# S5 output products in four parts among wide products, the opening's S5 exponential between additions of squares, and products of a constant tile

### What does this kernel compute?

```python
def reference(x, c, ada_w, ...):
    c_act = jax.nn.silu(c)
    mod = (c_act @ ada_w[l] + ada_b[l])[:, None, :]
    sh1, sc1, gt1, sh2, sc2, gt2 = jnp.split(mod, 6, axis=-1)
    h = rms_norm(x, norm1_g[l]) * (1.0 + sc1) + sh1          # x: 1024 tokens x 1024
    proj = h @ w_in[l]
    gq, gk, gv, gr, glr, su, dq, dk, dv, gates = jnp.split(proj, split_pts, axis=-1)
    o_a = gla_mixer(gq, gk, gv, gr, glr, ...)                 # 4 heads, chunks of 64
    o_b = s5_mixer(su, ...)                                   # below
    o_c = diff_attention(dq, dk, dv, ...)                     # 4 heads
    merged = sum of sigmoid(gate) * (branch output @ w_branch)
    x = x + gt1 * (merged @ w_out[l])
    h = rms_norm(x, norm2_g[l]) * (1.0 + sc2) + sh2
    x = x + gt2 * conv_gated_mlp(h, ffn_w_up, ffn_conv_w, ffn_conv_b, ffn_w_down)

def s5_mixer(u, lam_re, lam_im, b_re, b_im, c_re, c_im, d_skip, log_dt, glu_w, glu_b):
    dt = jnp.exp(log_dt)[:, None]
    lam_bar = jnp.exp(lam * dt)                               # complex, 32 groups x 64 states
    b_bar = ((lam_bar - 1.0) / lam)[..., None] * b
    bu = jnp.einsum('bsgh,gph->bsgp', ug, b_bar)
    xs = associative scan of x[t] = lam_bar * x[t-1] + bu[t]
    y = jnp.einsum('bsgp,ghp->bsgh', xs, c).real + d_skip * u
    g = jax.nn.gelu(y)
    return g * jax.nn.sigmoid(g @ glu_w + glu_b)
```

### What was edited?

- The 48 products of `outputs(q)` become four parts of 12 (one pair of groups each in each part), put between k blocks of the windows dk 0, dk 2 and dv 3, and before the gates 13 to 16. The tile Y 3 moves from pA/pB to pX, and the steps PT 3, K 3 and V 3 go before gates 2, 3 and 8.
- `keep_clock(dst, n)` is new on TensorE: n products of a constant 128x128 tile by itself into a PSUM tile that nobody reads: 14 after the sums of squares, 8 after k block 0 of the opening, 12 before the up projection.
- The opening's exponential of the S5 growth on VectorE is cut in three (reduce, series, scale) and put between the additions of squares. The low part of h block 0 is computed ahead of modulation 1, the third low weight after the normalisation of block 1; `s5_ratio` and `s5_input_scale` go ahead of the split of g_lr; w_lr is loaded ahead of x.
- Loads and reductions of ada rows come earlier, the tables of the last S5 quarter move from behind the weights of head 3 to ahead of its score maxima.

```diff
--- before.py
+++ after.py
@@ -105,8 +105,9 @@
 
 
 AFTER_DK = {0: [], 1: [("V", 1)], 2: [], 3: [("V", 2)]}
-AFTER_DV = {0: [("PT", 1), ("K", 1)], 1: [("Y", 1)], 2: [("PT", 2), ("K", 2)], 3: [("Y", 2)]}
-BEFORE_GATE = {6: [("PT", 3)], 8: [("K", 3)], 12: [("V", 3)], 18: [("Y", 3)]}
+AFTER_DV = {0: [("PT", 1), ("K", 1)], 1: [], 2: [("PT", 2), ("K", 2)], 3: []}
+BEFORE_GATE = {2: [("PT", 3)], 3: [("K", 3)], 8: [("V", 3)]}
+Y_GATE = 13
 
 RAW_GATES = 12
 
@@ -166,14 +167,20 @@
     win(("dq", 0), C_DQ)
     aux(("Y", 0))
     for h in range(DH):
+        if h == 2:
+            aux(("Y", 1))
         prefix(("dk", h), C_DK + h * P)
         aux(*AFTER_DK[h])
         prefix(("dv", h), C_DV + h * P)
         aux(*AFTER_DV[h])
+        if h == 3:
+            aux(("Y", 2))
         if h < DH - 1:
             win(("dq", h + 1), C_DQ + (h + 1) * P)
     for n in range(3 * KD):
         aux(*BEFORE_GATE.get(n, ()))
+        if n == Y_GATE:
+            aux(("Y", 3))
         win(("gate", n // KD, n % KD), C_GATE + n * P)
     for b in BRANCHES:
         if b == 1:
@@ -407,6 +414,8 @@
     for name, _, _ in tiles:
         if name == STARTUP[2]:
             slots.append((pX, s("pX_full"), s("pX_free"), 1))
+        elif name == ("Y", S5T - 1):
+            slots.append((pX, s("pX_full"), s("pX_free"), 2))
         elif name == LAGGED:
             slots.append((pY, s("pY_full"), s("pY_free"), 1))
         else:
@@ -509,13 +518,13 @@
 
         sp.dma_start(cols[:], a["cols"]).then_inc(s("cols_in"), 16)
         sp.dma_start(c_row[:], a["c"]).then_inc(s("c_in"), 16)
+        sp.dma_start(lr_raw[:], a["w_lr"]).then_inc(s("lr_in"), 16)
         for n, (k0, k1) in enumerate(X_PARTS):
             sp.dma_start(xT[:, k0:k1], a["x"][:, k0:k1]).then_inc(s(f"x_in{n}"), 16)
         ada_pairs = a["ada"][0:ADA_FIRST].rearrange("(two k) p d -> k p two d", two=2)
         for k in range(KD):
             sp.dma_start(ada_first[k], ada_pairs[k]).then_inc(s(f"row_loaded{k}"), 16)
             if k == 0:
-                sp.dma_start(lr_raw[:], a["w_lr"]).then_inc(s("lr_in"), 16)
                 load(0)
                 load(1)
             if k == 1:
@@ -615,26 +624,26 @@
         u_in(0)
         ada_pair(1)
         ada_pair(2)
+        ada_pair(3)
         toep(0)
-        ada_pair(3)
+        ada_pair(4)
         u_out(2)
-        ada_pair(4)
+        ada_pair(5)
         u_out(3)
-        ada_pair(5)
+        ada_pair(6)
+        ada_pair(7)
+        ada_pair(8)
         y_out(0)
         u_in(1)
-        ada_pair(6)
         y_in(0)
-        ada_pair(7)
         toep(1)
-        ada_pair(8)
         ada_pair(9)
         ada_pair(10)
+        ada_pair(11)
+        ada_pair(12)
         y_out(1)
         u_in(2)
         y_in(1)
-        ada_pair(11)
-        ada_pair(12)
         ada_pair(13)
         toep(2)
         ada_pair(14)
@@ -756,6 +765,13 @@
             if n < 2:
                 ins.then_inc(s("sum_used"), 1)
 
+        def keep_clock(dst, n):
+
+            for _ in range(n):
+                mm(dst[:, 0:P], ones[:], ones[:], start=True, stop=True)
+
+        keep_clock(pB, 14)
+
         def z(i):
 
             pe.wait_ge(s("lr_split"), 1)
@@ -801,23 +817,25 @@
                                  s_PT[:, r, pr, 64 * gp:64 * gp + 64], s_U[:, 2 * pr + gp, :], start=True, stop=True)
             ends(("V", q), ins)
 
-        def outputs(q):
-
-            pe.wait_ge(s("X_ready"), q + 1)
-            pe.wait_ge(s("Toep_in"), 16 * LC * (q + 1))
-            psum = start_tile(("Y", q))
-            dst = [psum[:, grp_col(g):grp_col(g) + NCQ] for g in range(8)]
-            for pr in range(PQ):
-                both = ((2 * pr, slice(0, 64)), (2 * pr + 1, slice(64, 128)))
-                for g, _ in both:
-                    mm(dst[g], s_Toep[:, g, :], s_U[:, g, C0:NC8], start=True, stop=False)
-                for r in range(2):
-                    for g, half in both:
-                        ins = mm(dst[g], s_G[r][half, pr, 1:9, :].rearrange("p a b -> p (a b)"),
-                                 s_V[half, r, pr, C0 - 1:NC8 - 1], start=False, stop=(r == 1))
-            ends(("Y", q), ins)
-
-        s5_step = {"PT": PT, "K": K, "V": states, "Y": outputs}
+        def outputs(q, pr):
+
+            if pr == 0:
+                pe.wait_ge(s("X_ready"), q + 1)
+                pe.wait_ge(s("Toep_in"), 16 * LC * (q + 1))
+                start_tile(("Y", q))
+            psum = slots[number[("Y", q)]][0]
+            both = ((2 * pr, slice(0, 64)), (2 * pr + 1, slice(64, 128)))
+            dst = {g: psum[:, grp_col(g):grp_col(g) + NCQ] for g, _ in both}
+            for g, _ in both:
+                mm(dst[g], s_Toep[:, g, :], s_U[:, g, C0:NC8], start=True, stop=False)
+            for r in range(2):
+                for g, half in both:
+                    ins = mm(dst[g], s_G[r][half, pr, 1:9, :].rearrange("p a b -> p (a b)"),
+                             s_V[half, r, pr, C0 - 1:NC8 - 1], start=False, stop=(r == 1))
+            if pr == PQ - 1:
+                ends(("Y", q), ins)
+
+        s5_step = {"PT": PT, "K": K, "V": states}
 
 
         def keys_T(i):
@@ -913,6 +931,8 @@
             pe.wait_ge(s("h_ready"), k + 1)
             for name in STARTUP:
                 with_lo(name, k)
+            if k == 0:
+                keep_clock(pY, 8)
         split_products(LAGGED, KD - 1)
 
         def gates_and_values():
@@ -1011,10 +1031,14 @@
                 ins.then_inc(s("d_scores"), 1)
 
         rows(("dq", 0), h_q)
-        outputs(0)
         for h in range(DH):
-            last = {1: lambda: halo_scores(h - 1), 6: lambda: weights_T(h - 1)} if h else gla_head(3)
-            window(("dk", h), mid=last | {7: lambda: q_sums(h)})
+            if h == 0:
+                mid = gla_head(3) | {0: lambda: outputs(0, 0), 2: lambda: outputs(0, 1), 4: lambda: outputs(0, 2), 6: lambda: outputs(0, 3)}
+            else:
+                mid = {2: lambda: halo_scores(h - 1), 6: lambda: weights_T(h - 1)}
+            if h == 2:
+                mid |= {1: lambda: outputs(1, 0), 3: lambda: outputs(1, 1), 4: lambda: outputs(1, 2), 5: lambda: outputs(1, 3)}
+            window(("dk", h), mid=mid | {7: lambda: q_sums(h)})
             for step, q in AFTER_DK[h]:
                 s5_step[step](q)
             if h:
@@ -1022,7 +1046,16 @@
             mid = {4: lambda: k_sums(h)}
             if h:
                 mid |= {5: lambda: values(h - 1), 7: lambda: out_sums(h - 1)}
+            if h == DH - 1:
+                def last_sums():
+                    out_sums(h - 1)
+                    outputs(2, 1)
+
+                mid |= {6: lambda: outputs(2, 0), 7: last_sums}
             window(("dv", h), mid=mid)
+            if h == DH - 1:
+                outputs(2, 2)
+                outputs(2, 3)
             for step, q in AFTER_DV[h]:
                 s5_step[step](q)
             if h < DH - 1:
@@ -1032,6 +1065,8 @@
         for n in range(3 * KD):
             for step, q in BEFORE_GATE.get(n, ()):
                 s5_step[step](q)
+            if Y_GATE <= n < Y_GATE + PQ:
+                outputs(3, n - Y_GATE)
             rows(("gate", n // KD, n % KD), h_q)
             if n == 0:
                 scores(DH - 1)
@@ -1056,6 +1091,7 @@
             if j:
                 square_sum(j - 1)
         square_sum(KD - 1).then_inc(s("ss2_full"), 1)
+        keep_clock(pY, 12)
         for c in range(NF):
             for ag in range(2):
                 rows(("up", c, ag), h2, ready="h2_ready" if c == 0 and ag == 0 else None)
@@ -1207,9 +1243,9 @@
             w()
             act_(g_sq[:], g_sq[:], ACT.Exp, scale=-0.5).then_inc(s("g_rstd_ready"), 1)
 
-        value_rows(0)
         src = full(act, "lr")
         act_(g_lr[:], src[:], ACT.Copy).then_inc(s("lr_hi"), 1)
+        value_rows(0)
         high(4)
         value_T(0)
         log_sigmoid(0)
@@ -1285,17 +1321,18 @@
         for h in range(DH):
             if h == 0:
                 queries(0)
-                outputs(0)
+                high(11)
                 act.wait_ge(s("g_y_ready"), 3)
                 gla_norm(3)
-                high(11)
-
+                outputs(0)
                 act.wait_ge(s("g_y_ready"), GLA_HEADS)
                 act.dma_start(d_R[:], a["R"]).then_inc(s("R_in"), 16)
                 act.dma_start(d_Rh[:], a["Rh"]).then_inc(s("R_in"), 16)
             else:
                 halo_exp(h - 1)
                 high(11 + 2 * h)
+                if h == 2:
+                    outputs(1)
                 weights_T(h - 1)
                 act.wait_ge(s("d_hscores"), h)
             query_rstd(h)
@@ -1320,6 +1357,8 @@
             if h == 0:
                 act.wait_ge(s("u_out"), 16 * S5T)
             act_(d_vT[:], src[:], ACT.Copy).then_inc(free(("dv", h)), 1)
+            if h == DH - 1:
+                outputs(2)
             for step, q in AFTER_DV[h]:
                 s5_step[step](q)
             if h < DH - 1:
@@ -1328,6 +1367,8 @@
```

(61 more changed lines are left out.)

### What does the profiler show before the change?

The page is one execution under the profiler, slowest core; times in us unless marked ns, Lnnn a source line. Parts: engine busy times, 40 slices in busy tenths (PEclk is TensorE's granted clock), DMA queues, the critical chain, the costliest instruction groups (busy, mean ns, idle before and its releaser), DMA issues.

```text
span 621.9 us, 9218 instructions; the slowest of 8 cores (591.2 to 621.9 us)
## 1 busy us (share of the span) xinstructions
PE 585.8 (94%) x3582; PEld 499.1 (80%) x3582; DVE 399.3 (64%) x940; ACT 216.5 (35%) x348; POOL 71.9 (12%) x127
## 2 busy tenths in 40 slices
PE   4589999999999998999999999999999799999996
PEld 1268887888888776786786788999999799999985
DVE  5799568985956489994989948450231344444683
ACT  4645342512511143422443234231111423333571
POOL 1300001000221102001020010200000012222200
PEclk9959999999999899998999979998888688888899
DMA  8993144631563632535423355676977588898681
GB/s 228 327 325 131 68 136 134 205 102 42 141 197 120 218 119 74 165 107 144 170 74 82 102 198 173 187 232 182 285 237 231 176 232 277 276 302 245 227 306 34
DMA packets 33133, 112.12 MB, mean 180 GB/s; under 512 B 3713, under 2 KB 6593, under 8 KB 32706
## 3 DMA queue, kind: packets, MB, share of 16 engines
q1 hardware_dynamic: 24546, 87.27, 43.7%
q0 software_dynamic: 6848, 22.71, 11.6%
q10 hardware_dynamic: 1696, 1.55, 1.1%
HBM read 107.44 MB, written 2.90 MB: 177 GB/s over the span
## 4 chain that ended last, share of the span: by engine, by line
PE 65%; DVE 21%; DMA 5%; ACT 4%; issue 3%; POOL 0%; DVEq 0%; SPq 0%; ACTq 0%; POOLq 0%
PE pB L719 13%; PE pA L719 13%; PE pB L673 12%; PE pX L1070 5%; DMA ada_ring<-in_ada 4%; PE pA L673 3%; DVE ada_ring L1510 3%; PE pA L733 2%; PE pB L733 2%; PE pY L673 2%; PE pX L673 2%; DMA xT<-in_x 1%; DVE w_lo L1533 1%; DVE ada_place L1510 1%; PE pA L800 1%
## 5 line engine op out<-in xcount | busy, mean ns | idle before, releaser
L673 PE MATMUL pB<-h_hi,w_lo 128*128 128x512 f32 x208 | 64.1, 396 | 0.0
L673 PE MATMUL pB<-h_hi,w_hi 128*128 128x512 f32 x176 | 59.9, 422 | 1.8 <-DVE w_lo L1533 1.8
L673 PE MATMUL pB<-h_lo,w_hi 128*128 128x512 f32 x176 | 55.1, 394 | 0.0
L719 PE MATMUL pB<-h,w_raw 128*128 128x130 f32 x352 | 52.3, 313 | 2.9 <-DVE h L1958 2.9
L719 PEld LDWEIGHTS pB<-h,w_raw 128*128 128x128 f32 x352 | 50.2, 228 | 3.1 <-issue 3.1
L719 PE MATMUL pA<-h,w_raw 128*128 128x130 f32 x352 | 51.7, 311 | 0.0
L719 PEld LDWEIGHTS pA<-h,w_raw 128*128 128x128 f32 x352 | 49.9, 227 | 0.0
L673 PEld LDWEIGHTS pB<-h_hi,w_lo 128*128 128x128 f32 x208 | 39.5, 190 | 8.8
L1510 DVE CUSTOM_DVE_ANT_0 ada_ring<-ada_ring,c_bc 128x1024 f32<-128x1024 f32 x34 | 40.2, 1219 | 7.0 <-DMA ada_ring<-in_ada 6.9
L673 PEld LDWEIGHTS pB<-h_hi,w_hi 128*128 128x128 f32 x176 | 31.4, 191 | 12.5 <-issue 7.3
L673 PEld LDWEIGHTS pB<-h_lo,w_hi 128*128 128x128 f32 x176 | 33.3, 189 | 7.5
(11 more groups left out here) (436 smaller groups left out, 1161.6 us busy)
## 6 DMA issues: line engine op xcount, KB each, us to landing
w_raw<-in_w_in SPq DMA_DIRECT2D x52, 512.0 KB, 4.7
w_raw<-in_w_up SPq DMA_DIRECT2D x44, 512.0 KB, 4.9
ada_ring<-in_ada POOLq DMA_DIRECT2D x16, 1024.0 KB, 6.4
down_raw<-in_w_down SPq DMA_DIRECT2D x22, 512.0 KB, 6.5
ada_place<-in_ada SPq DMA_DIRECT2D x7, 1024.0 KB, 24.0
w_raw<-in_w_branch SPq DMA_DIRECT2D x12, 512.0 KB, 5.4
w_raw<-in_w_out SPq DMA_DIRECT2D x8, 512.0 KB, 4.8
xT<-in_x SPq DMA_DIRECT2D x3, 1024.0 KB, 10.4
```

The costliest lines, as they stand in the source:

```text
L673: ins = mm(dst[:, hf * HALF:(hf + 1) * HALF], w[:, k, :], h[:, k, hf * HALF:(hf + 1) * HALF], start=start, stop=stop)
L719: ins = mm(dst[:, 0:width], w_raw[:, raw_slot[u], k - k0, :], rhs[:, k, :], start=(k == 0), stop=(k == total - 1))
```

### How long did it take before?

| what | value |
|---|---|
| time, median of 3 runs | 621.99 us (621.11 to 624.2) |
| time of the profiled execution | 623.72 us |
| its span, slowest core (core 2) | 621.9 us; all cores 591.2 to 621.9 us |
| busy share of the span | PE 94%, PE weight loads 80%, DVE 64%, ACT 35%, POOL 12% |
| chain that ended last | PE 65%, DVE 21%, DMA 5%, ACT 4%, issue 3% |
| mean granted clock of the cores | 0.913 (core 2) to 0.977 (core 4) |
| granted clock, 360 to 372 us (third S5 output and what follows) | 0.72, PE busy 12.00 us |
| granted clock, 425 to 480 us | 0.83, PE busy 54.48 us |
| granted clock, 500 to 560 us | 0.81, PE busy 60.00 us |

### Did it help?

Run time went down by 4.6%.

The first comparison gave 601.43 us for the changed kernel (median of four executions, 591.5 to 611.22) against 622.25 us (median of four, 621.11 to 624.2), and a ratio of 0.9535 (95% interval 0.9496 to 0.9575), that is about 593 us or 29 us less. The forecast was 607 us, 15 us less, range 599 to 614.

A forecast was written before the change was run, and what follows sets the result against it. TensorE was taken as the bound, slowed by low clock or waits, sharing the opening with VectorE. Gains of 7 + 7.5 + 0.5 + 2 less 2 us of costs made 15 us: 607 us, range 599 to 614.

The forecast's parts named there:

- The opening, forecast 7 us: Before the first products: 2.5 us from moving the exponential, 1 to 2 from splitting h earlier, about 3 from constant products.
- the 3 us for a kept clock: In the opening, constant-tile products were to keep TensorE's clock up, worth about 3 us.
- the 5.0 us of exponential ahead of the first modulation: VectorE's exponential, 19.47 to 24.51 us; moving most of it into gaps between additions was to give 2.5 us.
- The first three outputs, forecast 7.5 us: Low clock after three bursts of 48 narrow products would mostly vanish in quarters: worth 10.3 us, counted as 7.5.
- 2.8 us for such waits: Between the first two output bursts VectorE is busy 56.73 of 65 us, so 10.3 us was cut to 7.5.
- The fall after the first output: Clock mean 0.77 over 15 us behind the burst, 3.45 us of full-clock work lost; quarters should mostly remove it.
- The gates, forecast 1 us of waits less 0.5 us for the last output: Near gates 1 to 3, tables ahead of head 3's maxima cost about 1 us; quartering the last burst gains 0.5.
- Ahead of the up projection, forecast 2 us: TensorE waits 2.90 us, then its first products are slow; twelve constant products there should give 2 us.
- the 2.31 us that it took as the goal: Up projection: the first 16 products take 3.81 us, against 2.31 us for 16 later ones.
- The way to the other side that was named: Quarters lower the clock longer in head windows and tables delay head 3: 12 us loss against 7 gain, 627 us.

### Why was the prediction wrong?

The forecast was a gain of 15 us on 622 us. The recorded ratio was 0.9535, 29 us, outside the range. Both numbers hide what the change does, which is 6.8 us.

**The main cause of the measured 29 us is the clock of the kernel before, not the change.** The 622 us were taken with a stretch of 160 us (432 to 592 us on cores 0, 2 and 3) at a granted clock of 0.81, where the branches and the up projection took 150.0 us instead of 127.5. Without such a stretch the kernel before takes 600.6 to 603.9 us (7 executions), the changed kernel 591.5 to 597.6 us (10 executions). The recorded ratio set executions of the changed kernel without the stretch against executions of the kernel before with it; about 22 of its 29 us are that. The page had shown it: clock digits of 8 from slice 28 on for core 2, while cores 4 and 5 of the same execution stayed at full clock in that stage and ended at 591.2 and 602.8 us. The table ahead of the prediction listed the 0.81, and the prediction kept it in its base as a property of the kernel. That was the failed step for the range: its base of 622 us held 20 us that a second measurement need not have.

The change's own gain, in mean core span without the stretch, adds up in three steps: the new orders and places alone take it from 595.9 to 593.9 us, the outputs in quarters on top of them to 588.1, and the constant products to 587.6. Forecast were 15 us; here they are 8.3, and 6.8 in the time of the slowest core.

The Trainium skill, "TensorE: Matmul & The Clock Gate", section "Seeing it yourself", tells of a peak-current limiter that takes a die to 13/16 of the clock (0.8125) once three of its cores run dense products, and holds it while the load lasts. The 0.81 agrees. The rest does not agree with the runs here: with whole outputs the stretch went from about 110 to 268 us and ended while all cores kept multiplying; in the same execution cores 4 and 5 had none while 6 and 7 had it; in a profiled execution of the changed kernel only cores 2 and 3 of their die had it; and 17 of 53 executions of the two kernels had none at all.

**Did the change make the stretch rarer?** It was in 28 of 35 executions of the kernel before and in 8 of 18 of the changed kernel, but on the one chip where both ran often and it showed in both, in 13 of 17 and 6 of 8; on another it was in 10 of 11 of the kernel before and in none of 6 of the changed one. The constants do not keep it away: 9 of 12 executions of the kernel before with the constants had it, and 7 of 10 of the changed kernel without them. What sets it off was not found, and whether the change has a part in its frequency stays open.

Term by term, the rest of the sum:

- *The opening, forecast 7 us, measured 3.1 (first z product at 83.7, then 80.6 us).* The step that failed most is the 3 us for a kept clock: without the constants the gain is still 2.7 us, so they give 0.4. The clock was not worthless there. In the kernel before, a core at 0.50 from 38 to 47 us had its first z product at 85.5 us and one at 1.00 at 81.3, of which about 2.7 us are the clock's. But the new order alone raised the clock of the opening from 0.66 to 0.80 in the mean of the cores, and the constants take TensorE's own time. Added alone to the kernel before they ended 1.2 us (core 3) and 2.3 us (core 0) after the next block of h was ready, and moved the first z product by 0.1 us. Of the 5.0 us of exponential ahead of the first modulation only 1.6 were won (24.51 to 22.96 us), since the modulation then waits 1.95 us for its rows of ada.
- *The first three outputs, forecast 7.5 us.* Within the changed kernel the quarters save 6.8 us in the two stages from the first Y product to the last scores: with whole outputs the clock is 0.96 instead of 1.00 from the first to the last scores. The mechanism, low clock behind each burst, was right. But some is lost again behind the last scores, so 3.9 us of mean span are left with the constants and 5.8 without. And quarters in the old order gained nothing in the long stage between the scores (134.6 for 134.5 us): the clock came back, and the idle time of TensorE went from 4.6 to 7.3 us. The prediction took off 2.8 us for such waits; they took all of the gain there. It priced the quarters and the order of VectorE apart, and missed that the second is the condition of the first. With the new orders, TensorE idles 1.9 us there even with whole outputs, and the stage falls by 5 us before any quarter (134.5 to 129.1 on two cores, 129.8 as a mean of eight without the constants) and by about 4 more with them. VectorE has 14 reductions of ada rows in that stage in place of 18, a term that the sum left out.
- *The fall after the first output is not gone.* TensorE waits 0.97 us ahead of the first quarter on every core; behind it and the first 12 narrow products the clock fell to 0.50 for 10 us on core 1 and stayed at 1.00 on core 0, so the stage took 45.2 and 38.9 us. The time is that of the slowest of eight cores, which fits a gain of 6.8 us where the mean core gained 8.3.
- *The gates, forecast 1 us of waits less 0.5 us for the last output, measured 2.9 us lost.* The tables for the last quarter of S5, put ahead of head 3's score maxima, hold VectorE while TensorE waits 3.5 us for the maxima, on every core; where the tables stay behind, there is no such wait. The clock falls behind it on seven of eight cores: the stage took 61.0 us on core 7, at 1.00, and up to 63.2 elsewhere. Two lines of the changed kernel, the wait and the stretch that holds it:

```profile
PE pX L970 <- DVE nmx L1958: 3.5, 1, 3.5
```

```profile
363.90:374.00 10.10, 6.58 (x33) 4.90 (x33) 7.55 (x17) 3.81 (x8) 0.91 (x1) 0.84 0.61 221
```

- *Ahead of the up projection, forecast 2 us, measured 1.0 to 1.4* (128.1 and 128.5 us for the stage in two runs without the constants, 127.1 with them on seven of eight cores). Here the constants did what they were for: TensorE's clock was 1.00 from 464 to 478 us on all eight cores, and they ended 0.22 us before the first product could start. The first 16 products still took 3.10 us against 1.95 for the next, because h comes in eight parts 0.39 us apart (first and last of them on VectorE, core 1, below). That pace, and not the clock, is the floor which the forecast did not have; and the 2.31 us that it took as the goal were products at 0.81, which take 1.95 at 1.00. In the kernel before, the constants alone made no difference in time that could be measured (ratio 0.9988).

```profile
470.93 0.16 DVE L2012 TENSOR_TENSOR h<-h,cols 128x2 f32<-128x2 f32 x1
...
473.64 0.16 DVE L2012 TENSOR_TENSOR h<-h,cols 128x2 f32<-128x2 f32 x1 [0.22 <-ACT h L1409]
```

- *Left out of the sum:* from the first z to the first Y product it now takes 112.0 us in place of 111.0. That is the wait of 0.97 us ahead of the first output, for ScalarE's work on the queries of head 0. It is there in each kernel that has this output inside the window dk 0, whole or in quarters and with the old order of VectorE too, and in none that has it ahead of the window.

The sum of the stages is 10.0 us between the profiled executions (591.6 to 581.6 us), where the one of the changed kernel is its fastest; over all executions it is 8.3 us in the mean span and 6.8 in the time. The way to the other side that was named, quarters that pull the clock down through whole windows, did not happen.

### What carries over to other kernels?

Before a time is taken as the base of a forecast, look at the granted clock of all cores, not of the slowest: where cores of the same execution do the same stage in 127 and in 150 us, the longer one is not the kernel's. Products that only keep the clock take the engine's own time: 12 of them in a wait of 2.9 us saved about 1 us of their stage, while 8 of them in a gap of 0.7 to 2.0 us ran past it and, with 14 more ahead of them, saved 0.1. A high busy share of another engine (VectorE, 17.9 of 18 us) does not prove that the clock is hidden behind it; compare cores of one execution that had different clocks in that stage. Small products spread among wide ones keep the clock, but the won time is lost again to waits unless the engine that feeds them is relieved first, and the slowest core keeps whatever fall is left.

### What was not expected of the hardware?

- A third level of the granted clock, 0.81, comes and goes. In three profiled executions it lasted from about 110 to 268 us, in one of the kernel before from 432 to 592 us on three cores and from about 488 us to the end on cores 6 and 7. It nearly always takes cores in neighbours (0 and 1, 2 and 3, 4 and 5, 6 and 7), one pair or several. The kernel before is 10 to 24 us longer with it (median 14), and in two executions 66 and 70 us, where two cores had a mean clock of about 0.81 over their whole span.
- Cores that run the same program on the same chip differ by up to 6 us in a stage of 40 us (38.9 to 45.2 us), by whether the clock falls behind the same wait of 0.97 us and the same 12 narrow products. With the outputs whole, the clock fell behind 48 such products although TensorE counts as busy for all of the 15 us around them (195 to 210 us on core 2 of the kernel before, granted clock 0.77).
